# Two more weight tiles sent, rounded and multiplied in column halves; a table sent later; rotation angles on GpSimd

## The chip, the cores and the metric

The kernel runs on the 8 cores of one Trainium2 chip. Each core has a matrix engine (TensorE, PE in the rows), a vector engine (VectorE, DVE), an activation engine (ScalarE, ACT), GpSimd (POOL) and SyncE (SP), which here only issues transfers. The cores do not talk to each other. The metric is the device time in microseconds of the slowest core, as the median of several executions.

## The reference

One encoder block on 2048 tokens of width 1024, in float32, cut here to what the change touches:

```
h    = rmsnorm(x, mix_norm_w)
proj = h @ w_in                       # q, k, v, gate (512 columns each), conv a, b
ang  = positions * ROPE_THETA ** (-arange(64) / 64)
q, k = rotary(q, cos(ang), sin(ang)), rotary(k, ...) * 128 ** -0.5
lg   = log_sigmoid(ret_decay)         # decay rates of 4 heads, forward and backward
y_ret  = silu(gate) * groupnorm(retention(q, k, v, lg))
y_conv = silu(layernorm(depthwise_conv(a * sigmoid(b))))
x = x + concat(y_ret, y_conv) @ w_out
x = x + cross_attention(rmsnorm(x), rmsnorm(mem))
x = x + square(relu(rmsnorm(x) @ w_ff1)) @ w_ff2
out = rmsnorm(x)
```

The rotation needs the sine and cosine of `ang`, which is first brought into the range from -pi to pi.

## The kernel before

Each core owns 256 tokens and, for the retention's state, also computes the keys and values of the 1792 others. All weights go through the core as 128 tiles of 128 partitions x 1024 columns (512 KB), in ten slots of `wraw`. A product with float32 accuracy is made of three products of the fast float32 form: ScalarE rounds a tile into its high part `whi` (line 954, `split_high`; the row gain of the norm is multiplied in), VectorE (line 1234, `split_low`) or GpSimd (line 443) makes the rest, the low part, in place of the raw tile, and TensorE multiplies high by high, low activations by high weights, and high activations by low weights. The activations are split the same way: for the mixing projections `xth_hi` is rounded by ScalarE (line 970) and `xth_lo` made by GpSimd (line 389).

The program is written as one instruction stream per engine, in a fixed order, and the streams meet only at semaphores. Nothing is reordered at run time. `w_full` says that a tile has landed, `w_hi` and `w_lo` count rounded high and low parts, `w_used` counts tiles that TensorE is done with, and releases their slots.

The beginning concerns us. SP issues the transfers in this order: `first` (8 norm columns and the first 128 rows of the transposed activations), tile 0 in two halves of 512 columns, then for k = 1 to 7 the activations of step k (144 KB) and tile k, with `table` (156 KB: norm columns, convolution taps, decay logits, rotary frequencies, positions, distances) behind tile 1; then tiles 8 and 9, the core's own rows `x_own`, the edge rows, and further tiles as slots come free. Tiles 0 to 7 hold the columns of q and of the gate; tiles 8 to 15 those of the convolution group; 16 to 23 those of k and v.

TensorE first runs 14 matmuls on a tile of ones (line 523), then tile 0 in column halves, each as soon as its high part is there (lines 529 and 532, low parts at 536). Tiles 1 to 7 go through `tokens_by_columns`: it waits for the whole high part, runs 8 matmuls (line 479), waits for the low part and runs 4 more (line 486). A `turn` (lines 548 and 550), ahead of tile 11, moves the row factors into PSUM; it needs the statistics of the core's own rows and the first eviction of q (line 996).

VectorE has in its stream, between the low parts of tiles 1 to 7, nine small steps for the decay rates (`decays`) and eight steps for the rotation angles: a copy of the positions, their product with the frequencies, the number of turns by adding and taking away a large constant, three subtractions of parts of 2 pi, a clamp, and the absolute value (line 1295). ScalarE makes sine and cosine from them only after it has rounded tile 23.

ScalarE's stream opens with a small transfer of 8 bytes per partition out of the weight tiles into `touch`, on its own queue.

## Time and profile before

| | |
|---|---|
| Median of 3 executions | 582.4 us (582.05 to 582.41) |
| The profiled execution | 582.52 us, of which the span of the slowest core (core 6) is 580.7 us |
| Spans of the eight cores | 579.2 to 580.7 us |
| TensorE busy | 572.5 us, 99% of the span |
| VectorE, ScalarE, GpSimd busy | 412.2 (71%), 268.0 (46%), 220.8 us (38%) |
| Read from HBM | 87.46 MB |

The span runs from the first to the last instruction of a core; the time of an execution also holds what lies around it. Busy time of TensorE is modelled, since matmuls are pipelined: where one row follows the next without a gap, the pace is read from the difference of their starts. A row such as `x8` stands for eight merged instructions, and the brackets at its end name the idle time ahead of them and what ended it.

### The profile page before, as it was taken

Reading aid. Unit: us, or ns where it says so; the run is one execution under the profiler, and the core shown is the slowest. Engines: PE = TensorE matmul, PEld = TensorE weight load, DVE = VectorE, ACT = ScalarE, POOL = GpSimd, SP = SyncE. Lnnn points to the kernel's source line nnn. Section 1 sums busy time; section 2 is a strip of 40 time slices with the busy share of each in tenths; the row PEclk is TensorE's granted clock in tenths of the full one; section 3 lists DMA queues with packets and bytes.
Section 4 is the critical chain, followed back from the end, with each engine's and each line's share of the span. In section 5 each row is a group of like instructions: output and inputs, shape, how many; then the busy total and the mean of one; then the engine's idle time right before and its main releaser. Section 6 shows DMA issues by size and latency. Waiting matters only on the chain.

```text
span 580.7 us, 8215 instructions; the slowest of 8 cores (579.2 to 580.7 us)
## 1 busy us (share of the span) xinstructions
PE 572.5 (99%) x3304; PEld 499.7 (86%) x3304; DVE 412.2 (71%) x619; ACT 268.0 (46%) x414; POOL 220.8 (38%) x121
## 2 busy tenths in 40 slices
PE   8999999999999999999999999999999999999996
PEld 6799888888888888889988998889998988989975
DVE  3979948999999523755963777546796595695773
ACT  4889744111112212826352965445647156164253
POOL 3300055422224432339581033200663472562553
PEclk9999999999999999999999999999999999999999
DMA  8998301122232142487295543445555555555501
GB/s 226 327 334 267 109 1 72 73 73 73 75 142 74 74 144 73 164 183 271 74 284 186 178 149 110 144 146 182 182 189 185 196 188 184 182 185 183 176 1 73
DMA packets 25861, 89.04 MB, mean 153 GB/s; under 512 B 3008, under 2 KB 4288, under 8 KB 25696
## 3 DMA queue, kind: packets, MB, share of 16 engines
q1 hardware_dynamic: 25536, 88.32, 46.3%
q8 instruction: 26, 0.43, 0.3%
q10 hardware_dynamic: 288, 0.20, 0.1%
q14 instruction: 11, 0.09, 0.1%
HBM read 87.46 MB, written 1.05 MB: 152 GB/s over the span
## 4 chain that ended last, share of the span: by engine, by line
PE 96%; DMA 2%; ACT 1%; SPq 1%; DVE 0%; issue 0%; DVEq 0%
PE ps L479 18%; PE ps L608 18%; PE ps L486 9%; PE ps L610 9%; PE ps L892 5%; PE ps L899 5%; PE ps L893 5%; PE ps L499 4%; PE ps L505 4%; PE ps L500 4%; PE ps L577 3%; PE ps L627 2%; PE ps L928 2%; DMA wraw<-in_tiles 2%; PE ps L581 1%; PE ps L865 1%
## 5 line engine op out<-in xcount | busy, mean ns | idle before, releaser
L443 POOL TENSOR_TENSOR wraw_r<-wraw,whi 128x1024 fp32r<-128x1024 f32 x48 | 127.3, 2670 | 162.7 <-ACT whi L954 162.7
L608 PE MATMUL ps<-whi,chunk_reg_r 128*128 128x512 f32 x448 | 123.8, 398 | 0.0
L608 PEld LDWEIGHTS ps<-whi,chunk_reg_r 128*128 128x128 f32 x448 | 83.1, 188 | 19.5
L1234 DVE SCALAR_TENSOR_TENSOR wraw_r<-wraw,table,whi 128x512 fp32r<-128x512 f32 x80 | 91.9, 1217 | 4.8 <-ACT whi L954 4.7
L954 ACT ACTIVATE whi<-wraw 128x1024 fp32r<-128x1024 f32 x64 | 65.2, 1057 | 11.8 <-DMA wraw<-in_tiles 11.7
L610 PE MATMUL ps<-wraw_r,chunk_reg_r 128*128 128x512 f32 x224 | 70.4, 395 | 0.0
L1016 ACT ACTIVATE chunk_reg_r<-chunk_reg 128x1024 fp32r<-128x1024 f32 x14 | 14.8, 1059 | 104.4 <-DMA chunk_reg<-in_xt_rest 104.4
L892 PE MATMUL ps<-rope_reg_r,whi 128*128 128x256 f32 x256 | 62.1, 281 | 0.2 <-DVE rope_reg_r L1527 0.2
L893 PE MATMUL ps<-rope_reg_r,whi 128*128 128x256 f32 x256 | 62.0, 281 | 0.0
L397 POOL TENSOR_TENSOR rope_reg<-rope_reg 128x512 f32<-128x512 f32 x16 | 20.8, 1297 | 99.8 <-DVE rope_reg L1360 99.8
L479 PE MATMUL ps<-whi,chunk_reg_r 128*128 128x512 f32 x224 | 56.8, 395 | 0.0
L1393 DVE SCALAR_TENSOR_TENSOR acc_reg<-own_reg,table,acc_reg 128x256 f32<-128x256 f32 x120 | 56.4, 543 | 0.0
L610 PEld LDWEIGHTS ps<-wraw_r,chunk_reg_r 128*128 128x128 f32 x224 | 42.0, 187 | 10.3
L954 ACT ACTIVATE whi<-wraw,table 128x512 fp32r<-128x512 f32 x80 | 50.2, 716 | 0.0
L479 PEld LDWEIGHTS ps<-whi,chunk_reg_r 128*128 128x128 f32 x224 | 41.5, 188 | 9.6
L892 PEld LDWEIGHTS ps<-rope_reg_r,whi 128*128 128x128 f32 x256 | 48.2, 188 | 0.7 <-issue 0.4
L893 PEld LDWEIGHTS ps<-rope_reg_r,whi 128*128 128x128 f32 x256 | 48.3, 188 | 0.3
L1181 ACT ACTIVATE acc_reg<-ps 128x512 f32<-128x512 f32 x16 | 8.7, 596 | 81.8 <-PE ps L899 81.8
L1234 DVE SCALAR_TENSOR_TENSOR wraw_r<-wraw,first,whi 128x512 fp32r<-128x512 f32 (+1 forms) x33 | 32.2, 1016 | 11.3 <-ACT whi L954 11.0
L393 POOL TENSOR_TENSOR chunk_reg_r<-chunk_reg,chunk_reg_r 128x1024 fp32r<-128x1024 f32 x14 | 35.2, 2511 | 11.9 <-ACT chunk_reg_r L1016 11.9
L1617 DVE TENSOR_TENSOR acc_reg<-acc_reg 128x512 f32<-128x512 f32 x16 | 10.4, 689 | 41.0 <-ACT acc_reg L1181 41.0
L1356 DVE TENSOR_TENSOR rope_reg<-ps,rope_reg 128x512 f32<-128x512 f32 x14 | 9.7, 692 | 36.6 <-PE ps L610 36.3
(275 smaller groups left out, 1136.2 us busy)
## 6 DMA issues: line engine op xcount, KB each, us to landing
wraw<-in_tiles SPq DMA_DIRECT2D x127, 512.0 KB, 3.6
chunk_reg<-in_xt_rest SPq DMA_DIRECT2D x14, 512.0 KB, 4.6
rope_reg<-in_x_rest SPq DMA_DIRECT2D x14, 512.0 KB, 5.6
res<-in_x_own SPq DMA_DIRECT2D x2, 512.0 KB, 14.4
own_reg<-in_mem_t SPq DMA_DIRECT2D x1, 1024.0 KB, 8.9
rope_reg<-in_mem SPq DMA_DIRECT2D x2, 512.0 KB, 3.2
own_reg<-in_xt_halo SPq DMA_DIRECT2D x7, 144.0 KB, 8.9
wraw<-in_tile_first SPq DMA_DIRECT2D x2, 256.0 KB, 5.0
```

The lines of the kernel that those rows point to most:

```text
L393: pool.tensor_tensor(xc_lo[r % 2], xc_raw[r % 2], xc_hi[r % 2], ALU.subtract).then_inc(xc_l, 1)
L443: pool.tensor_tensor(wlo[:, s, :], wraw[:, s, :], whi[:, s, :], ALU.subtract).then_inc(w_lo_pool, 1)
L479: mm(ps[:, banks[n_cols * t + c], :], x, whi[:, s, cut], start=(first and a == 0 and opening), stop=False)
L486: ins = mm(ps[:, banks[n_cols * t + c], :], hi(k, t), wlo[:, s, cut], start=False, stop=(last and a == len(ks) - 1))
L608: mm(ps[:, pair + c, :], x, whi[:, s, 512 * c:512 * c + 512], start=(k == 0 and opening), stop=False)
L610: ins = mm(ps[:, pair + c, :], high, wlo[:, s, 512 * c:512 * c + 512], start=False, stop=(k == KT - 1))
L892: mm(block(m), w, act_hi[:, k, :], start=(k == 0 and m % 2 == 0), stop=False, skip_group_check=True)
L893: mm(block(m), w, act_lo[:, k, :], start=False, stop=False, skip_group_check=True)
L899: ins = mm(block(m), w, act_hi[:, k, :], start=False, stop=(k == KT - 1), skip_group_check=True)
L954: act.activation(whi[:, s, cut], wraw[:, s, cut], ACT.Copy, scale=scale).then_inc(w_hi, 1)
L1234: dve.scalar_tensor_tensor(out=wlo[:, s, cut], in0=wraw[:, s, cut], scalar=norm_col(c), in1=whi[:, s, cut], op0=ALU.mult, op1=ALU.subtract ...
L1393: ins = dve.scalar_tensor_tensor(out=acc[:, c, :], in0=src, scalar=w, in1=acc[:, c, :], op0=ALU.mult, op1=ALU.add)
```

## The change

The transfers of tiles 1 and 2 are cut into halves of 512 columns with a semaphore each, like those of tile 0; ScalarE and VectorE round them in halves; TensorE takes tiles 0 to 2 by one loop over halves. The table is issued behind tile 7. The decay logits move from the table into the `first` transfer, so the decay steps no longer need the table. The `touch` transfer and the two waits tied to it and to the table on ScalarE are gone. The rotation angles, all but the absolute value, are made by GpSimd behind its last `xth_lo`; as it takes a multiply and an add as two steps, they use a spare piece of the region that chunk 1 of the other tokens is loaded into, so SP waits for the angles ahead of that load.

```diff
 def tile_halves(i):
-    if i == 0:
-        return [C_MIX, C_MIX]
+    if i < 3:
+        return [C_MIX + i, C_MIX + i]
...
-        first = alloc("first", [P, KT + W])
-        dec, freq = table[:, B_DEC:B_DEC + 8], table[:, B_FREQ:B_FREQ + HALF]
+        first = alloc("first", [P, KT + W + 8])
+        dec, freq = first[:, KT + W:KT + W + 8], table[:, B_FREQ:B_FREQ + HALF]
...
             for k in range(1, KT):
                 load_xth(k)
-                load_tile(QG + k)
-                if k == 1:
-                    sp.dma_start(table[:, :], d["table"]).then_inc(cols_in, 16)
+                if k < 3:
+                    sp.dma_start(wraw[:, k, 0:512], d["tiles"][k - 1][:, 0:512]).then_inc(w_first[k], 16)
+                    sp.dma_start(wraw[:, k, 512:1024], d["tiles"][k - 1][:, 512:1024]).then_inc(w_full[k], 16)
+                else:
+                    load_tile(QG + k)
+            sp.dma_start(table[:, :], d["table"]).then_inc(cols_in, 16)
...
             for i in range(KV + 2, XK):
                 load_tile(i)
+            sp.wait_ge(tab, 11)
             load_chunk(1)
...
+            def angles():                      # GpSimd
+                n_pos = RC + TT
+                off = view(chunk_reg, 3072, n_pos, HALF)
+                def step(ins, n):
+                    ins.then_inc(tab, 1)
+                    pool.wait_ge(tab, n)
+                pool.wait_ge(cols_in, 16)
+                step(pool.tensor_copy(pos_f[:, :], pos_i[:, :]), 1)
+                step(pool.tensor_tensor(ang, ..., ALU.mult), 2)
+                step(pool.tensor_scalar(turns, ang, float(1 / (2 * np.pi)), MAGIC, ALU.mult, ALU.add), 3)
+                step(pool.tensor_scalar(turns, turns, -MAGIC, None, ALU.add), 4)
+                for m, part in enumerate(TWO_PI_PARTS):
+                    step(pool.tensor_scalar(off, turns, -part, None, ALU.mult), 5 + 2 * m)
+                    step(pool.tensor_tensor(ang, ang, off, ALU.add), 6 + 2 * m)
+                step(pool.tensor_scalar(ang, ang, 3.1415925, -3.1415925, ALU.min, ALU.max), 11)
...
-            for c in range(2):                 # TensorE, tile 0
...
-            for k in range(1, KT):
+            for k in range(3):
+                for c in range(2):
+                    cut = slice(512 * c, 512 * c + 512)
+                    pe.wait_ge(w_hi, 2 * k + c + 1)
+                    for t in range(TT):
+                        mm(..., own_hi(k, t), whi[:, k, cut], start=(k == 0), stop=False)
+                    pe.wait_ge(xth_l, k + 1)
+                    for t in range(TT):
+                        mm(..., own_lo(k, t), whi[:, k, cut], start=False, stop=False)
+                for c in range(2):
+                    pe.wait_ge(w_lo, 2 * k + c + 1)
+                    for t in range(TT):
+                        ins = mm(..., own_hi(k, t), wlo[:, k, 512 * c:512 * c + 512], start=False, stop=False)
+                ins.then_inc(w_used, 1)
+            for k in range(3, KT):
                 tokens_by_columns(QG + k, [k], (4, 6, 5, 7), own_hi, own_lo, 2, False, k == KT - 1, ...)
...
-            act.dma_start(touch[:, :], d["tiles"][0][:, 0:2]).then_inc(touched, 16)
...
-                    act.wait_ge(cols_in, 16)
...
-            act.wait_ge(touched, 16)
...
-            split_low(0, 1)                    # VectorE
-            dve.wait_ge(cols_in, 16)
-            decays(0, 1)
...
+            dve.wait_ge(xth_in[0], 16)
+            decays(0, 1)
+            split_low(0, 1, 2, 3)
+            decays(1, 2)
+            split_low(4, 5, 6, 7)
+            dve.wait_ge(cols_in, 16)
             decays(2, 6)
             split_low(8, 9, 10)
             decays(6, 9)
...
-            split_low(17, 18, 19)
+            split_low(17, 18)
+            dve.wait_ge(tab, 11)
+            dve.scalar_tensor_tensor(out=turns, in0=ang, scalar=-1.0, in1=ang, op0=ALU.mult, op1=ALU.max).then_inc(tab_abs, 1)
+            split_low(19)
```

The order of SP's transfers at the start, before:

```order
L316 DMA first<-in_first 128x296
L317 DMA wraw<-in_tile_first 128x512
L318 DMA wraw<-in_tile_first 128x512
L303 DMA own_reg<-in_xt_halo 128x288
L300 DMA wraw<-in_tiles 128x1024
L323 DMA table<-in_table 128x312
L303 DMA own_reg<-in_xt_halo 128x288
L300 DMA wraw<-in_tiles 128x1024
```

and in the changed kernel:

```order
L314 DMA first<-in_first 128x304
L315 DMA wraw<-in_tile_first 128x512
L316 DMA wraw<-in_tile_first 128x512
L301 DMA own_reg<-in_xt_halo 128x288
L320 DMA wraw<-in_tiles 128x512
L321 DMA wraw<-in_tiles 128x512
L301 DMA own_reg<-in_xt_halo 128x288
L320 DMA wraw<-in_tiles 128x512
L321 DMA wraw<-in_tiles 128x512
```

Tiles 1 and 2 are two transfers each, and the table no longer stands ahead of the activations and the weights of step 2.

On TensorE, from the matmuls on ones to the end of tile 2, before:

```order
L523 MATMUL ps<-ones 128x128 x14
L529 MATMUL ps<-whi,own_reg_r 128x512 x2
L532 MATMUL ps<-whi,own_reg_r 128x512 x2
L529 MATMUL ps<-whi,own_reg_r 128x512 x2
L532 MATMUL ps<-whi,own_reg_r 128x512 x2
L536 MATMUL ps<-wraw_r,own_reg_r 128x512 x4
L479 MATMUL ps<-whi,own_reg_r 128x512 x8
L486 MATMUL ps<-wraw_r,own_reg_r 128x512 x4
L479 MATMUL ps<-whi,own_reg_r 128x512 x8
L486 MATMUL ps<-wraw_r,own_reg_r 128x512 x4
```

and tiles 1 and 2 in the changed kernel:

```order
L555 MATMUL ps<-whi,own_reg_r 128x512 x2
L558 MATMUL ps<-whi,own_reg_r 128x512 x2
L555 MATMUL ps<-whi,own_reg_r 128x512 x2
L558 MATMUL ps<-whi,own_reg_r 128x512 x2
L562 MATMUL ps<-wraw_r,own_reg_r 128x512 x4
L555 MATMUL ps<-whi,own_reg_r 128x512 x2
L558 MATMUL ps<-whi,own_reg_r 128x512 x2
L555 MATMUL ps<-whi,own_reg_r 128x512 x2
L558 MATMUL ps<-whi,own_reg_r 128x512 x2
L562 MATMUL ps<-wraw_r,own_reg_r 128x512 x4
```

The number of matmuls is the same; in a tile the four that need the first column half now stand ahead of the four that need the second.

On VectorE the low parts of the first tiles, before (`lg` are the decay steps, `pos_f` and `rope_reg` the angles):

```order
L1234 SCALAR_TENSOR_TENSOR wraw_r<-wraw,first,whi 128x512 x2
L1234 SCALAR_TENSOR_TENSOR wraw_r<-wraw,first,whi 128x1024
L1255 SCALAR_TENSOR_TENSOR lg<-table 128x8
L1279 CAST pos_f<-table 128x16
L1280 TENSOR_TENSOR rope_reg<-pos_f,table 128x1024
L1234 SCALAR_TENSOR_TENSOR wraw_r<-wraw,first,whi 128x1024
L1257 TENSOR_SCALAR lg<-lg 128x8
L1284 TENSOR_SCALAR rope_reg<-rope_reg 128x1024
L1234 SCALAR_TENSOR_TENSOR wraw_r<-wraw,first,whi 128x1024
```

and in the changed kernel:

```order
L1278 SCALAR_TENSOR_TENSOR lg<-first 128x8
L1257 SCALAR_TENSOR_TENSOR wraw_r<-wraw,first,whi 128x512 x6
L1257 SCALAR_TENSOR_TENSOR wraw_r<-wraw,first,whi 128x1024
L1280 TENSOR_SCALAR lg<-lg 128x8
L1257 SCALAR_TENSOR_TENSOR wraw_r<-wraw,first,whi 128x1024 x4
```

The angle steps are gone from between the low parts; they now stand in GpSimd's stream.

## Rows read from the trace of the kernel before

**Rows 1.** waits of TensorE, core 6 (waiting line, released by: us, times, longest)

```profile
PE ps L479 <- ACT whi L954: 1.4, 2, 1.1
```

**Rows 2.** timeline of TensorE, core 6 (start us, us, instructions, idle before)

```profile
1.09 6.15 PE L523 MATMUL ps<-ones 128*128 128x128 f32 x28 [1.09 <-POOL ones L372]
7.00 0.71 PE L529 MATMUL ps<-whi,own_reg_r 128*128 128x512 f32 x2
...
11.42 2.13 PE L479 MATMUL ps<-whi,own_reg_r 128*128 128x512 f32 x8 [1.11 <-ACT whi L954]
...
14.73 2.13 PE L479 MATMUL ps<-whi,own_reg_r 128*128 128x512 f32 x8 [0.24 <-ACT whi L954]
...
17.63 2.03 PE L479 MATMUL ps<-whi,own_reg_r 128*128 128x512 f32 x8
...
25.41 1.20 PE L486 MATMUL ps<-wraw_r,own_reg_r 128*128 128x512 f32 x4
...
32.05 0.29 PE L499 MATMUL ps<-own_reg_r,whi 128*128 128x288 f32 x1
...
41.61 0.60 PE L548 MATMUL ps<-ident,rope_reg 128*128 128x128 f32 x4
```

**Rows 3.** timeline of TensorE, core 6, later tiles

```profile
44.91 1.23 PE L505 MATMUL ps<-own_reg_r,wraw_r 128*128 128x288 f32 x8
...
66.22 1.09 PE L581 MATMUL ps<-wraw_r,own_reg_r 128*128 128x512 f32 x4
...
69.02 1.09 PE L581 MATMUL ps<-wraw_r,own_reg_r 128*128 128x512 f32 x4
```

**Rows 4.** spans and clocks of the cores, one of them

```profile
core 4: 579.2 us, clock 0.998
```

**Rows 5.** timeline of TensorE, core 4, its tile 3

```profile
16.54 2.03 PE L479 MATMUL ps<-whi,own_reg_r 128*128 128x512 f32 x8
```

**Rows 6.** timeline of ScalarE, core 6, high parts of tiles 0 to 3

```profile
5.47 0.72 ACT L954 ACTIVATE whi<-wraw,first 128x512 fp32r<-128x512 f32 x1 [1.92 <-DMA wraw<-in_tile_first]
7.40 0.72 ACT L954 ACTIVATE whi<-wraw,first 128x512 fp32r<-128x512 f32 x1 [1.20 <-DMA wraw<-in_tile_first]
...
10.22 1.15 ACT L954 ACTIVATE whi<-wraw,first 128x1024 fp32r<-128x1024 f32 x1 [1.64 <-DMA wraw<-in_tiles]
...
13.52 1.15 ACT L954 ACTIVATE whi<-wraw,first 128x1024 fp32r<-128x1024 f32 x1 [1.52 <-DMA wraw<-in_tiles]
...
15.16 1.15 ACT L954 ACTIVATE whi<-wraw,first 128x1024 fp32r<-128x1024 f32 x1
```

**Rows 7.** stretches of 1 us, core 6 (last columns: granted clock, DMA share, GB/s)

```profile
4.00:5.00 1.00, 1.00 (x7) 1.00 (x6) 0.00 (x0) 0.00 (x0) 0.43 (x1) 1.00 0.44 18
...
10.00:11.00 1.00, 0.31 (x2) 0.00 (x0) 0.00 (x0) 0.78 (x1) 0.00 (x0) 1.00 1.08 283
```

**Rows 8.** timeline of VectorE, core 6, low parts of tiles 3 and 5

```profile
18.20 1.28 DVE L1234 SCALAR_TENSOR_TENSOR wraw_r<-wraw,first,whi 128x1024 fp32r<-128x1024 f32 x1
...
23.62 1.74 DVE L1234 SCALAR_TENSOR_TENSOR wraw_r<-wraw,first,whi 128x1024 fp32r<-128x1024 f32 x1
```

**Rows 9.** timeline of VectorE, core 6, low parts of tiles 17 to 19

```profile
57.63 3.67 DVE L1234 SCALAR_TENSOR_TENSOR wraw_r<-wraw,first,whi 128x1024 fp32r<-128x1024 f32 x3
```

**Rows 10.** timeline of ScalarE, core 6, row squares, then the evictions

```profile
30.67 1.06 ACT L966 ACTIVATE rope_reg<-res 128x1024 f32<-128x1024 f32 x1 [2.69 <-DMA res<-in_x_own]
...
38.95 1.09 ACT L996 ACTIVATE own_reg<-ps 128x512 f32<-128x512 f32 x2 [0.46 <-DVE r_edge L1298]
...
41.35 1.27 ACT L998 ACTIVATE gate_reg<-ps,r_own 128x512 f32<-128x512 f32 x2
```

**Rows 11.** timeline of GpSimd, core 6, its last work before 70 us

```profile
23.47 0.81 POOL L389 TENSOR_TENSOR own_reg_r<-own_reg,own_reg_r 128x288 fp32r<-128x288 f32 x1 [0.97 <-ACT own_reg_r L970]
```

**Rows 12.** instructions of line 393 (duration ns min, median, max)

```profile
L393 POOL TENSOR_TENSOR chunk_reg_r<-chunk_reg,chunk_reg_r x14: 2390/2408/3382, 74.2 to 235.9; 128x1024 fp32r<-128x1024 f32 x14
```

**Rows 13.** groups of GpSimd (count, busy us, mean ns)

```profile
L379 POOL IOTA state_reg<- 128x512 f32 x1 | 0.6, 563 | 0.0
```

More of the change, by code:

```diff
@@ L39 @@
 N_COLS = C_TAP + CT * TAPS
-B_DEC = N_COLS
-B_FREQ = B_DEC + 8
+B_FREQ = N_COLS
 B_POS = B_FREQ + HALF
@@ L152, in norm_col @@
             return (first if c < KT else table)[:, c:c + 1]
-        touch = alloc("touch", [P, 2])
         whi = alloc("whi", [P, SLOTS, 1024], F32R)
@@ L244, in build @@
         cols_in, x_own_in, mt_in, gn_in, fin_in = (sem(n) for n in ("cols_in", "x_own_in", "mt_in", "gn_in", "fin_in"))
-        w_first, touched = sem("w_first"), sem("touched")
+        w_first = [sem(f"w_first{i}") for i in range(3)]
         xth_in = [sem(f"xth_in{k}") for k in range(KT)]
@@ L1293, in _ @@
             decays(6, 9)
-            step(tab, dve.tensor_scalar(ang, ang, 3.1415925, -3.1415925, ALU.min, ALU.max), 8)
-            dve.scalar_tensor_tensor(out=turns, in0=ang, scalar=-1.0, in1=ang, op0=ALU.mult, op1=ALU.max).then_inc(tab_abs, 1)
             dve.wait_ge(own_sd, 2)
@@ L1756, in with_table @@
     over = lambda v: np.broadcast_to(v, (P, v.shape[1]))
-    parts = [shared["cols"], over(shared["decay"]), over(shared["rope_freq"]), own["pos"].view(np.float32),
+    parts = [shared["cols"], over(shared["rope_freq"]), own["pos"].view(np.float32),
              own["dist"].reshape(P, 2 * RC), own["side"].reshape(P, 2 * RC)]
-    both = {**shared, **own, "table": np.concatenate(parts, 1), "first": np.concatenate([shared["cols"][:, 0:KT], own["xt_first"]], 1)}
+    both = {**shared, **own, "table": np.concatenate(parts, 1), "first": np.concatenate([shared["cols"][:, 0:KT], own["xt_first"], over(shared["decay"])], 1)}
     return {n: v for n, v in both.items() if n not in ("cols", "decay", "rope_freq", "pos", "dist", "side", "xt_first")}
```

38 lines of the change are left out of this document (10 added, 28 removed).

## The prediction

> **What bounds the kernel now.** I read the page's busy shares first: TensorE is busy 99% of the span, so a microsecond counts only where it is a microsecond of TensorE. Next the waits of TensorE: apart from the opening wait of 1.1 us for the constants and two of 0.2 us, the whole list is line 479 waiting twice for ScalarE's high parts, 1.4 us [rows 1]. The timeline puts both waits ahead of weight tiles 1 and 2 [rows 2]. From tile 3 on there is none that the profile names. A tile of 12 matmuls of 512 columns takes 69.02 - 66.22 = 2.80 us when nothing stops it [rows 3], 0.233 us a matmul. From 11.42 to 17.63, tiles 1 and 2 took 6.21 us for 5.60 us of work, and the idle before 11.42 was 1.11 us [rows 2]: 0.61 + 1.11 = 1.72 us lost before tile 3 starts. From 17.63 to 32.05 five tiles took 14.42 us against 14.00: another 0.42 us that no wait row names. One piece of it shows: the low parts of tile 5 start at 25.41 [rows 2], just behind VectorE's low part, 23.62 + 1.74 = 25.36 [rows 8].
>
> The start of tile 3 carries through to the end: on core 6 the span is 580.7 and tile 3 starts at 17.63 [rows 2], 563.1 apart; on core 4 it is 579.2 - 16.54 = 562.7 [rows 4, 5]. So what is won before tile 3 should be won at the end, unless something tied to the transfers and not to TensorE comes late in between. The granted clock is 1.00 in the idle stretch too [rows 7], which is the 2.4 GHz level, so the clock has nothing to give back.
>
> What makes tiles 1 and 2 late is arrival: ScalarE waits for the transfer, and starts tile 1 at 10.22 and tile 2 at 13.52, each with 1.5 us or more of idle time that a DMA ended [rows 6]. The rings are full (share 1.08 at 283 GB/s in the idle stretch, [rows 7]), so order and bytes decide, and not the issuing.
>
> **The change, part by part (core 6, the slowest).**
>
> Halves of tile 1. Tile 0 ends on TensorE at 11.42 - 1.11 = 10.31, and nothing here changes that: its first matmul, at 7.00, runs behind the warm-up (ends 7.24) and not behind the data (5.47 + 0.72 = 6.19) [rows 2, 6]. Tile 1 landed at 10.22. Its first half, 262 KB earlier at 283 GB/s, lands 0.9 us sooner, at 9.3; rounding a half takes 0.72 [rows 6], so it is ready at 10.0, before 10.31. The second half is ready at 10.22 + 0.72 = 10.94, and is wanted four matmuls after the start, at 11.24. Tile 1 then runs from 10.31 to 13.11: no wait. The low halves, one VectorE half each behind that, are wanted from 12.2.
>
> Table behind tile 7. 160 KB leave the queue ahead of tile 2: at about 300 GB/s 0.5 us. Tile 2 lands at 13.0 instead of 13.5, its first half at 12.1, ready at 12.8 before 13.11; the second ready at 13.7, wanted at 14.0. Tile 2 ends at 15.91. Tile 3 showed no DMA wait at 15.16 [rows 6], so it had landed by then; 0.5 less plus 1.15 of rounding gives 15.8 at the latest. Tile 3 starts at 15.91 instead of 17.63: **1.72 us** won. The covers here are thin, 0.1 to 0.3 us; if one is gone, its miss comes off the gain one to one. Two more issues on SP cost nothing, since tile 3's data lie in the full rings long after their issue.
>
> Angles off VectorE. Eight steps leave its queue between low parts of tiles 1 to 7 and ahead of the row statistics, and the decay rates no longer wait for the table. The low parts of tiles 3 to 7 should follow their high parts at once. Of the hidden 0.42 us I count **0.3 us**, between 0 and 0.42.
>
> Angles on GpSimd. Its last xth_lo ends at 24.3 and then nothing is queued until 70 us [rows 11]. New are four two-input steps of 128x1024 (2.39 to 3.38 us each, [rows 12]), six one-input steps and a small copy. No row shows a one-input arithmetic step there: the iota of 512 elements gives 2 x 0.56 = 1.1 us as the low end [rows 13], the slowest two-input step 3.4 us as the high end; I take 1.5 us, nearer to the iota. The sum is 4 x 2.4 + 6 x 1.5 + 0.3 = 19 us, ends 17 and 34: done at 43, at most at 59. Waiting for it are SP's load of chunk 1 with tiles 24 and 25 behind it (chunk 1 is rounded only near 69 us), and VectorE ahead of tile 19. VectorE comes there at about 60 - 2 = 58 [rows 9], and TensorE wants tile 19's low parts at 69.02 - 2 = 67 [rows 3]; behind the wait stand one 1.2 us step and one low part. Nothing, then, unless GpSimd ends past 64.
>
> Sharing. A VectorE low part of 1024 took 1.28 us alone and 1.74 us beside GpSimd [rows 8]. With GpSimd busy from 24 to about 45 us, some 15 us of VectorE's two-input work stretches by a third, 5 us; about four angle steps left the same stretch, each a pass over 1024 elements like a low part, which is as much. I count nothing, with 0.5 us as the high end. The Trainium skill (GPSIMD Engine Reference, Specifications) says that GpSimd shares its SBUF interfaces with VectorE and contends with instructions that have two SBUF inputs. By that rule the move costs where VectorE is late, and not where it waits for TensorE; the trace's two rows agree on the contention.
>
> Data that are tied to the transfers. The row squares start when x_own lands, 30.67 [rows 10]; the same bytes stand ahead of it as before. Without VectorE's 0.46 us of wait the q evictions start at 38.5, the first ends near 39.1; TensorE's turn, 41.61 before [rows 2], comes at 39.6. The gates end at 42.62 - 0.46 = 42.2 [rows 10], the two high halves of tile 12 at 43.5; it starts at 44.91 + 1.07 - 2.0 = 44.0 [rows 3]. Both hold by 0.5 us, so nothing is counted, and this caps the gain near 2.5 us. ScalarE's small "touch" transfer goes too; I count nothing for it, from 0 to the 1 us of the dip below.
>
> **Sum.** 1.72 + 0.3 = 2.0 us, less 0.1 because another core may then be the slowest: 1.9. The profiled execution took 582.52 us (span 580.7, the rest lies around it) and gives 580.6; the median of the three runs is 582.4, 0.1 lower: **580.5 us**. With all of 1.72 + 0.42 it is 580.2; differences under 0.2% (1.2 us, bound at 581.2) can't be told from none.
>
> **Rivals.**
> A. The halves don't land apart, or the touch was of use. In full rings the two halves may complete almost together. Then tile 1's first half is ready at 10.22 + 0.72 = 10.9, tile 2's at 13.7, tile 2 ends at 16.5 and tile 3 starts 1.1 us sooner than now: 581.3. Much the same, 581.5, comes out if the first reads of in_tiles stall as the first ones of in_tile_first did, 18 GB/s in one whole microsecond [rows 7]: a gain of 1.9 - 1.0. For it: that dip. Against it: on core 6 the two halves of tile 0 did arrive 1.9 us apart.
> B. Slower: small transfers are slow ones. The two 256 KB halves of tile 0 started ScalarE 7.40 - 5.47 = 1.93 us apart [rows 6], where 283 GB/s gives 0.93. If the halves of tiles 1 and 2 all move at that pace, four times 1.0 us are added: tile 3 lands at 14.7 + 4.0 = 18.7, is ready at 19.8 and starts 2.2 us later than now: 584.6. It decides from about 0.5 us per half, where tile 3 is ready at 17.8. Against it: the dip at 4 to 5 us belongs to the very first reads, and the 144 KB pieces between tiles go along at about 300 GB/s. The Trainium skill (DMA: Bandwidth & Descriptors, Rules for kernel authors) asks for 1 MiB or more per DMA, which speaks against halves. By the rule the change loses in the transfers what it wins in the overlap; full rings with 512 KB tiles at 283 GB/s do not settle it, because the rule is about transfers one by one.
> C. No gain: VectorE, slowed by GpSimd, or the row statistics come late and TensorE gives the gain back before 60 us: 582.0 to 582.6. For it: 0.5 us of cover at two places. Against it: those covers grow by what VectorE no longer does.
>
> **How the numbers follow.** Forecast 0.73 (its own range 580.0 to 581.2), A 0.16, C 0.07, B 0.04. The range takes A whole and stops short of C's far end: 579.9 to 582.0. Faster by over 0.2% has the forecast and a third of A: 0.78; the same, the rest of A with C: 0.18; slower: 0.04.
>
> **What would show it.** In the profile after: TensorE's waits for high parts ahead of tiles 1 and 2 gone or under 0.2 us; tile 3 starting near 15.9 and not 17.6; span minus that start still near 563, or 0.3 less; the two halves of a tile starting on ScalarE some 0.9 us apart. GpSimd's angle steps end between 41 and 59 us, with no wait of TensorE behind them. Wrong would be a DMA wait ahead of tile 3's rounding that ends past 15, or a new TensorE wait at the turn (near 40), at tile 12 (44) or at tile 19 (65).

## The result, and the profile after

The changed kernel takes 584.06 us (median of 22 runs), the kernel before 583.35 us beside it. The ratio is 1.0017, with a 95% interval from 1.0011 to 1.0023: slower by 1.0 us by the ratio, where 1.9 us less was forecast. Of the 3.6 us between the forecast of 580.5 and the measured time, 0.95 belong to the starting point: the three executions known before had a median of 582.4, all 22 have 583.35. Some executions of every kernel have the cores of one die at a lower granted clock throughout and are several per cent longer; the ratios and the medians of the experiments leave such executions out, the mean spans such cores. The profiled execution has a span of 582.3 us on its slowest core.

The page after, its span and busy times:

```profile
span 582.3 us, 8217 instructions; the slowest of 8 cores (580.9 to 582.3 us)
PE 572.1 (98%) x3304; PEld 499.3 (86%) x3304; DVE 412.6 (71%) x613; ACT 268.5 (46%) x416; POOL 248.2 (43%) x132
PE 89%; DVE 3%; DMA 3%; SPq 2%; ACT 2%; issue 1%; DVEq 0%; ACTq 0%
```

VectorE lost eight steps and is as busy as before; GpSimd has 27 us more. The last line, the chain by engine, now runs through VectorE and DMA for 3% each (before: 0% and 2%).

Core 3 shows the front of the program at its best. TensorE's waits there, then its timeline:

```profile
PE ps L529 <- DVE wraw_r L1257: 1.8, 3, 0.8
...
PE ps L555 <- ACT whi L980: 0.3, 1, 0.3
```

```profile
12.15 0.73 PE L555 MATMUL ps<-whi,own_reg_r 128*128 128x512 f32 x2 [0.32 <-ACT whi L980]
...
15.04 2.03 PE L503 MATMUL ps<-whi,own_reg_r 128*128 128x512 f32 x8
...
38.55 1.32 PE L529 MATMUL ps<-own_reg_r,wraw_r 128*128 128x288 f32 x8 [0.84 <-DVE wraw_r L1257]
...
53.74 1.33 PE L529 MATMUL ps<-own_reg_r,wraw_r 128*128 128x288 f32 x8 [0.62 <-DVE wraw_r L1257]
...
57.49 1.33 PE L529 MATMUL ps<-own_reg_r,wraw_r 128*128 128x288 f32 x8 [0.30 <-DVE wraw_r L1257]
```

Before, this core waited 0.54 and 0.56 us for ScalarE ahead of tiles 1 and 2 and started tile 3 at 17.06; now one wait of 0.3 is left, and tile 3 starts at 15.04. In their place stand three waits for VectorE's low parts (line 1257), of tiles 10, 14 and 15. Core 6, the slowest in both profiles and the one that the forecast was worked out for, gained much less ahead of tile 3: it waits 0.91 us in tile 0 and 0.97 ahead of tile 1 and starts tile 3 at 17.09, against 17.63 in [rows 2].

```profile
8.28 0.73 PE L555 MATMUL ps<-whi,own_reg_r 128*128 128x512 f32 x2 [0.91 <-ACT whi L980]
...
11.39 0.73 PE L555 MATMUL ps<-whi,own_reg_r 128*128 128x512 f32 x2 [0.97 <-ACT whi L980]
```

Core 0 lost at the front. It waited 1.91 us ahead of tile 1, and behind that wait TensorE's granted clock was 0.51 for 3 us, near its 1.2 GHz level: 9 matmuls in these 3 us, against 6 in the single us before them at 1.00 (2.4 GHz). Tile 3 starts at 18.88 there, 1.4 us later than before (17.49). Its wait, and a later stretch (columns: busy time of PE, PEld, DVE, ACT, POOL with counts, granted clock, DMA share, GB/s):

```profile
11.63 0.73 PE L555 MATMUL ps<-whi,own_reg_r 128*128 128x512 f32 x2 [1.91 <-ACT whi L980]
```

```profile
13.00:16.00 3.00, 3.00 (x9) 2.34 (x8) 1.71 (x4) 2.55 (x6) 1.86 (x2) 0.51 1.00 321
```

Cut at five marks, every profile of this study shows where time goes. The "turn" is where TensorE turns the row factors, between tiles 10 and 11 (41.61 in [rows 2]); tile 16 comes behind the last gate tile. Values are medians over the eight cores of one profiled execution, in us, so a row need not add up exactly. The last column is the mean span over the executions, of the cores whose mean granted clock was at least 0.996; one core's span scatters by 0.45 to 0.6 us around it in nearly all kernels.

| kernel | tile 3 starts | 3 to 8 | 8 to turn | turn to 16 | 16 to end | span | mean span (cores) |
|---|---|---|---|---|---|---|---|
| before | 17.10 | 14.21 | 9.57 | 17.14 | 521.96 | 580.1 | 580.27 (164) |
| after | 15.66 | 14.00 | 10.88 | 18.65 | 522.38 | 581.6 | 581.49 (150) |
| a_touch | 15.73 | 14.01 | 11.05 | 18.66 | 522.09 | 581.5 | 581.48 (62) |
| a_dve | 15.71 | 14.00 | 10.59 | 17.22 | 522.38 | 580.1 | 580.08 (68) |
| a_dve_touch | 15.54 | 14.00 | 10.63 | 17.23 | 521.96 | 579.8 | 579.96 (47) |
| b_pool | 17.03 | 14.00 | 9.57 | 17.93 | 522.11 | 581.0 | 581.02 (68) |
| b_notouch | 17.02 | 14.03 | 9.57 | 17.14 | 522.25 | 580.2 | 580.33 (78) |
| b_halves | 16.59 | 14.34 | 9.57 | 17.14 | 521.99 | 579.9 | 579.87 (90) |
| a_late | 15.97 | 14.00 | 9.58 | 17.14 | 522.46 | 579.3 | 579.22 (90) |
| a_late_whole | 16.82 | 14.00 | 9.57 | 17.14 | 522.00 | 579.9 | 579.46 (40) |
| a_late2 | 16.17 | 14.00 | 9.57 | 17.14 | 522.09 | 579.0 | 579.02 (87) |
| a_late2_notouch | 15.39 | 14.00 | 9.58 | 17.15 | 522.28 | 578.9 | 579.07 (48) |
| d_one | 16.34 | 14.00 | 10.67 | 18.03 | 522.64 | 582.2 | 581.92 (26) |
| d_two | 16.12 | 14.02 | 18.93 | 17.14 | 521.96 | 588.2 | 588.23 (4) |

The last column leaves out cores with a mean clock just below that, nearly all between 0.990 and 0.995. In the profiles TensorE's clock fell on these for some us behind a wait, so they belong to the price of a kernel, and the slowest core is often one of them. With them before has 580.36, after 581.53, a_dve 580.36 (14 of its 82 cores are such, 18 of 168 in after), d_one 581.98 and d_two 589.27 (28 of its 32); every other mean rises by 0.16 at most.

The first two rows of the table tell the change: 1.44 + 0.21 us won before tile 8, and 1.31 (before the turn), 1.51 (before tile 16) and 0.42 (the end) given back: -1.65 + 3.24 = 1.6 us more, against 1.5 between the two spans, and 1.2 between the means over many executions. Core 0, whose tile 3 starts last of all, lost nothing between tiles 8 and 16 (9.57 and 17.14, as before): on it TensorE came late enough for VectorE.

GpSimd and VectorE of core 6 show why. GpSimd's angle steps:

```profile
26.26 1.92 POOL L404 TENSOR_TENSOR rope_reg<-pos_f,table 128x1024 f32<-128x1024 f32 x1
28.27 1.05 POOL L406 TENSOR_SCALAR rope_reg<-rope_reg 128x1024 f32<-128x1024 f32 x1
29.41 3.11 POOL L407 TENSOR_SCALAR rope_reg<-rope_reg 128x1024 f32<-128x1024 f32 x1
32.60 2.78 POOL L409 TENSOR_SCALAR chunk_reg<-rope_reg 128x1024 f32<-128x1024 f32 x1
35.46 2.40 POOL L410 TENSOR_TENSOR rope_reg<-rope_reg,chunk_reg 128x1024 f32<-128x1024 f32 x1
37.95 3.09 POOL L409 TENSOR_SCALAR chunk_reg<-rope_reg 128x1024 f32<-128x1024 f32 x1
41.12 3.69 POOL L410 TENSOR_TENSOR rope_reg<-rope_reg,chunk_reg 128x1024 f32<-128x1024 f32 x1
...
47.76 3.31 POOL L410 TENSOR_TENSOR rope_reg<-rope_reg,chunk_reg 128x1024 f32<-128x1024 f32 x1
51.16 1.10 POOL L411 TENSOR_SCALAR rope_reg<-rope_reg 128x1024 f32<-128x1024 f32 x1
```

and VectorE beside them:

```profile
26.68 1.52 DVE L1288 TENSOR_TENSOR lg<-lg 128x8 f32<-128x8 f32 x1
...
35.76 4.09 DVE L1257 SCALAR_TENSOR_TENSOR wraw_r<-wraw,first,whi 128x512 fp32r<-128x512 f32 x2 [3.14 <-ACT whi L980]
...
41.15 1.40 DVE L1257 SCALAR_TENSOR_TENSOR wraw_r<-wraw,first,whi 128x512 fp32r<-128x512 f32 x2
...
48.40 0.41 DVE L1317 TENSOR_SCALAR state_reg<-state_reg 128x512 f32<-128x512 f32 x1
48.84 2.51 DVE L1318 TENSOR_SCALAR state_reg<-state_reg 128x512 f32<-128x512 f32 x1
```

A step on eight columns takes 1.52 us, where the one of its form in the kernel before, at 30.83, took 0.17. The same two halves take 1.40 at 41.15 and 4.09 at 35.76. Of two like steps on 512 columns one takes 0.41 and the next 2.51. This is no slowing by a share of bandwidth: some instructions go at full speed and others are longer by a lump, of 1.3 to 2.1 us in the three clearest cases, each while one of GpSimd's two-input steps (lines 404 and 410) is under way. Nor does VectorE always lose: the pair at 41.15 keeps its 1.40, and there GpSimd's step beside it (41.12) is the long one, 3.69 us against 2.40. Smaller lumps fall beside its one-input steps, as d_one below shows. The pair at 35.76 is tile 10's low part; behind it come the row factors, and for them ScalarE waits with the q evictions:

```profile
31.54 1.06 ACT L991 ACTIVATE rope_reg<-res 128x1024 f32<-128x1024 f32 x1 [1.47 <-DMA res<-in_x_own]
...
40.63 1.09 ACT L1019 ACTIVATE own_reg<-ps 128x512 f32<-128x512 f32 x2 [1.26 <-DVE r_edge L1308]
```

Against [rows 10], x_own landed 0.9 us later on this core and the wait for VectorE grew from 0.46 to 1.26: the evictions start at 40.63 instead of 38.95.

### The profile page after: what moved, and what is told of

It is laid out like the page before. It is cut to its first block, busy times and chain, and to the rows that moved or that the text cites. A ratio compares the mean times of both kernels' runs of the same rounds, so it can differ in the third digit from the quotient of the medians.

```text
span 582.3 us, 8217 instructions; the slowest of 8 cores (580.9 to 582.3 us)
## 1 busy us (share of the span) xinstructions
PE 572.1 (98%) x3304; PEld 499.3 (86%) x3304; DVE 412.6 (71%) x613; ACT 268.5 (46%) x416; POOL 248.2 (43%) x132
## 3 DMA queue, kind: packets, MB, share of 16 engines
HBM read 87.46 MB, written 1.05 MB: 152 GB/s over the span
## 4 chain that ended last, share of the span: by engine, by line
PE 89%; DVE 3%; DMA 3%; SPq 2%; ACT 2%; issue 1%; DVEq 0%; ACTq 0%
PE ps L634 18%; PE ps L503 16%; PE ps L636 9%; PE ps L510 8%; PE ps L918 5%; PE ps L925 5%; PE ps L919 5%; PE ps L529 3%; DMA res<-in_x_own 3%; PE ps L524 3%; PE ps L523 3%; PE ps L603 3%; PE ps L653 2%; PE ps L954 2%; DVE wraw_r L1257 2%; PE ps L607 1%
## 5 line engine op out<-in xcount | busy, mean ns | idle before, releaser
L636 PEld LDWEIGHTS ps<-wraw_r,chunk_reg_r 128*128 128x128 f32 x224 | 42.0, 187 | 10.2
L1257 DVE SCALAR_TENSOR_TENSOR wraw_r<-wraw,first,whi 128x512 fp32r<-128x512 f32 (+1 forms) x35 | 37.0, 1095 | 15.7 <-ACT whi L980 15.7
L925 PE MATMUL ps<-rope_reg_r,wraw_r 128*128 128x256 f32 x256 | 35.5, 281 | 0.0
```

The costliest lines, as they stand in the source:

```text
L636: ins = mm(ps[:, pair + c, :], high, wlo[:, s, 512 * c:512 * c + 512], start=False, stop=(k == KT - 1))
L925: ins = mm(block(m), w, act_hi[:, k, :], start=False, stop=(k == KT - 1), skip_group_check=True)
L1257: dve.scalar_tensor_tensor(out=wlo[:, s, cut], in0=wraw[:, s, cut], scalar=norm_col(c), in1=whi[:, s, cut], op0=ALU.mult, op1=ALU.subtract ...
```

## The experiments

Theory H (holding): an instruction of VectorE can be held until one of GpSimd is through, in lumps and not by a share, and VectorE is late at the turn and at tiles 14 and 15. Rival T: the transfers (x_own lands near 30.4) cap the turn near 40, whatever VectorE does. Rival U: the lost touch transfer costs the time. The expectations below call them G, R and Q. Names beginning with a are the changed kernel with an edit, with b the kernel before with one.

**a_dve: the angle steps back on VectorE**, behind the low parts of tiles 7 to 10; none on GpSimd.

```
-            angles()                         # GpSimd
+            <steps 1, 2> split_low(8) <steps 3, 4> split_low(9)
+            <three reduction steps> split_low(10) decays(6, 9) <clamp, absolute value>
```

> The changed kernel with one part undone: the eight angle steps are back on VectorE, now behind the low parts of tiles 7, 8 and 9, and GpSimd has none. Theory G (GpSimd's angle steps and VectorE's two-input instructions hold each other up between 25 and 52 us, which loses 2.2 to 2.7 us of TensorE between tiles 8 and 16): that loss goes, and 1.2 to 1.6 us under the kernel before are left, near 0.9975 of it. Rival R (the row statistics come late because of the order of the transfers, whoever makes the angles): it stays 1 us above before, 1.0017.

Measured: 583.89 us, ratio 1.0010 [0.9999, 1.0021], no clear difference from before and far from the 0.9975 expected; mean core span 580.08, 1.4 us below after (1.2 with the cores whose clock fell). From the turn to tile 16 the 1.4 us are gone (17.22). From tile 8 to the turn nothing came back (10.59). So GpSimd's work is what TensorE pays for behind the turn. The turn stays open: either T, or VectorE is late there for a new reason.

**a_touch: the touch transfer back.**

```
+            act.dma_start(touch[:, :], d["tiles"][0][:, 0:2]).then_inc(touched, 16)
...
+            act.wait_ge(touched, 16)
```

> The changed kernel with the small transfer on ScalarE's queue put back. Theory Q (the first transfer that ScalarE's queue issues takes 1.1 us longer to issue, 1.47 instead of 0.36 us; without the small one at the start it is the last output, and 0.3 to 0.4 us of that end up in the time): 0.3 to 0.4 us under the changed kernel, ratio to before 1.0011. Rival: the small transfer does nothing, 1.0017; or it warmed the weights' first reads, then tile 1 comes earlier too and it is 0.5 us or more.

Measured: ratio 1.0022 [1.0009, 1.0036], mean span 581.48 against 581.49. The end is 0.3 shorter, the mean the same. U falls.

**a_dve_touch: both edits.**

> The changed kernel with the angle steps on VectorE and the small transfer back on ScalarE's queue. By G and Q together 1.6 to 2.0 us under the kernel before, 0.9970. If G holds and Q does not: as a_dve. If neither: 1.0017.

Measured: too few executions for a ratio. 47 cores have a mean of 579.96, 0.3 under before where 1.6 to 2.0 were expected; turn and tile 16 lie as in a_dve, and the end is back at 521.96.

**b_pool: the kernel before, with only the angles moved to GpSimd.**

```
+            angles()                         # GpSimd, behind the last xth_lo
-            <eight angle steps among split_low(0) to split_low(10)>
+            split_low(17, 18); wait tab 11; <absolute value>; split_low(19)
```

> The kernel before with one part of the change alone: the angles on GpSimd behind its last xth_lo; tiles, table and the small transfer as before. Theory G: the hidden 0.4 us of VectorE's lateness at tiles 3 to 7 goes, and 1.5 to 2.7 us come between tiles 8 and 16; 1 to 2 us slower, 1.002 to 1.0035. Rival R: no loss there, 0.3 us faster or the same, 0.9995 to 1.000.

Measured: 583.84 us, ratio 1.0014 [1.0004, 1.0024], mean span 581.02 against 580.27. This part alone makes the old kernel slower by 0.8 us, less than the 1 to 2 expected. It takes the 0.2 us between tiles 3 and 8 away, as forecast, and adds 0.8 between the turn and tile 16. Tile 8 starts 1.4 us later here than in the changed kernel, and on six of the eight cores the way to the turn is not lengthened: what VectorE does late there has slack.

**b_notouch: the kernel before without the touch.**

> The kernel before without ScalarE's small touch transfer at the start (and its wait), nothing else changed. Theory (the tail): the touch was the first transfer that ScalarE's queue issues; without it the first is the output transfer at the very end, whose issue took 1.47 us in the changed kernel against 0.36 before, so the last 522 us (from tile 16 to the end) are 0.3 to 0.5 longer and nothing else moves: the mean span of an undisturbed core goes from 580.3 to 580.6-580.8. Rival (the touch warms the rings): the opening is slower as well, tile 0 or tile 1 landing later, and tile 3 starts up to 1 us later than the 16.5 to 17.6 of before: 581.3 or more. Rival (no use at all): nothing moves, 580.3.

Measured: ratio 1.0007 [0.9998, 1.0017], mean span 580.33 against 580.25 for before beside it. No effect that can be told, and tile 3 starts where it did.

**b_halves: the kernel before, with only tiles 1 and 2 in halves.**

```
-    if i == 0:
+    if i < 3:
         return [C_MIX + i, C_MIX + i]
...
-                load_tile(QG + k)
+                if k < 3:
+                    sp.dma_start(wraw[:, k, 0:512], ...); sp.dma_start(wraw[:, k, 512:1024], ...)
```

> The kernel before with one part of the change alone: weight tiles 1 and 2 sent, rounded and multiplied in column halves. Table, rotation angles, touch and everything else as before. Theory (front is good, what it wins must pass the turn after tile 10): tile 3 starts 1.0 to 1.7 us sooner than before, the five tiles behind it still take 14.0 to 14.4, the turn comes at 39.6 to 40.6 instead of 40.4 to 41.6 because the row statistics hang on x_own landing near 30.4, so part of the gain is lost there; from the turn to tile 16 17.15 as before. Mean span 579.2 to 579.8 against 580.3. Rival (halves bring nothing, all of the front's gain is the table's): tile 3 at the times of before, span 580.3. Rival (small transfers cost): tile 3 later, span over 581.

Measured: 582.46 us, ratio 0.9986 [0.9977, 0.9995], mean span 579.87: 0.4 us faster than before. This is a real gain, but not the 1.1 us that the wait of [rows 1] promised. Added up over the ScalarE waits of each core, before has 1.23 us ahead of tile 3 (0.6 to 1.7) and this kernel 0.74 (0 to 1.5): the halves end the waits on some cores, and on others tile 1 lands late and they still stand.

**a_late: the angles on VectorE where it is idle**, with the touch. Steps 1 to 5 among the low parts of tiles 8 and 9, the other reduction steps behind the row factors and tile 13, clamp and absolute value behind tile 16.

```
             split_low(9)
+            part_step(0)
             split_low(10)
             decays(6, 9)
...
+            part_step(1)
             split_low(12, 13)
+            part_step(2)
...
             split_low(15, 16)
+            <clamp, absolute value>
```

> The changed kernel with the touch back, and the rotation angles on VectorE again (none on GpSimd) but placed where it is idle: the multiply by the frequencies, the rounding to whole turns and the first part of the reduction among the low parts of tiles 8 and 9, the second and third part behind the row factors and tile 13, the clamp and the absolute value behind tile 16. Theory (order on VectorE, not the transfers, holds the turn): low part of tile 10 follows its high part at 35.2, the row factors are done by 38.1, TensorE turns at 38.6 to 39.3 (a start of tile 8 at 29.2 to 29.8 plus 9.6), tile 16 starts 17.2 later at 55.9 to 56.5, the rest takes 521.95: mean span 578.1 to 578.7, 1.5 to 2 us better than before, and the ratio under 0.998. Rival (the transfers hold it): x_own lands near 30.4 whatever VectorE does, the squares and the root end at 37.1, and the turn stays at 40.0 or later, span 579.5 to 580.

Measured: 581.49 us, ratio 0.9973 [0.9963, 0.9982], mean span 579.22. From tile 8 to the turn 9.58, from the turn to tile 16 17.14: both as before the change. The turn came at 39.2 to 39.8 on six cores (median of the eight 39.55). T falls as it was put: x_own lands where it did (median 30.65, against 30.30 before and 30.43 after), and the turn is not capped at 40. A cap by this transfer does exist, but lower. On core 4, the earliest, ScalarE can start the row squares only at 30.72, rounds tiles 10 and 11 behind them, and the turn comes 8.44 us after that start, 10.1 us from tile 8 and not 9.57:

```profile
30.72 1.06 ACT L971 ACTIVATE rope_reg<-res 128x1024 f32<-128x1024 f32 x1 [2.25 <-DMA res<-in_x_own]
```

```profile
39.16 0.68 PE L553 MATMUL ps<-ident,rope_reg 128*128 128x128 f32 x4
```

Cores 1 and 4 of a_late2_notouch have 8.45 us there too. In the changed kernel x_own lands at 30.34 on core 3, so the transfer would allow its turn at 38.8; TensorE would be there at 38.61, and it came at 40.01. The transfer can account for 0.2 of these 1.4 us. In a_dve VectorE was late for its own order (three reduction steps in front of tile 10's low part, two more steps behind it). The mean span missed my 578.1 to 578.7, since tile 3 started at 16.0 and not at 15.2 to 15.8, and since tile 17's low part, behind clamp and absolute value, held TensorE on the earliest cores (core 4):

```profile
61.62 1.20 PE L586 MATMUL ps<-wraw_r,own_reg_r 128*128 128x512 f32 x4 [0.41 <-DVE wraw_r L1238]
```

**a_late_whole: a_late with tiles 1 and 2 whole.**

> As a_late, but weight tiles 1 and 2 whole, as in the kernel before (table behind tile 7 and decay rates in the first transfer stay). Theory: what remains of the front's gain is the table's 0.5 us in the transfers and the low parts that no longer wait for angle steps: TensorE waits again ahead of tiles 1 and 2 (0.5 to 1.1 us each on the late cores), tile 3 starts 1.0 to 1.5 us later than in a_late, and all of it arrives at the end: mean span 1.0 to 1.5 above a_late, 579.2 to 579.9. Rival (turn held by the transfers): the turn is where it is in a_late, and the spans agree within 0.3.

Measured: too few executions for a ratio; the mean span of 40 cores is 579.46, 0.24 above a_late, where I expected 1.0 to 1.5. Tile 3 starts 0.85 later in the profiles, of which a_late gives 0.5 back at the end. Halves are worth 0.2 to 0.4 us by this pair and by b_halves. The larger part of what a_late wins over before (580.27 - 579.46 = 0.8) is in what this kernel keeps: the table behind tile 7, the early decay rates and the order on VectorE. No run tells these three apart.

**a_late2: clamp and absolute value behind tile 20's low part.**

```
             split_low(15, 16)
-            <clamp, absolute value>
...
             split_low(20)
+            <clamp, absolute value>
```

> a_late with its last two angle steps (clamp and absolute value, 1.9 us of VectorE) moved from behind the low part of tile 16 to behind that of tile 20. In a_late these two steps made the low part of tile 17 late: TensorE waited 0.41 us there on core 4, 0.30 on core 6, on the cores that reach tile 16 before 56.8. Theory: that wait goes, tile 20's low part is wanted some 5 us after it is made, so nothing takes its place: from the start of tile 16 to the issue of the output 518.9 on every core (a_late 518.9 to 519.55), the mean span of an undisturbed core falls by 0.2 to 0.4, to 578.8 to 579.0. Rival: the cores that are early meet another wait (a transfer) and the mean stays at 579.2.

Measured: 581.67 us, ratio 0.9978 [0.9968, 0.9988], mean span 579.02, 0.2 below a_late; the two ratios can't be told apart. From the start of tile 16 to the issue of the output it takes 518.86 to 518.90 on all eight cores (a_late: up to 519.55), so the wait at tile 17 is gone. This version beats both kernels: 1.3 us below before, 2.5 below after. TensorE's named waits on its core 4 are down to the opening one and two late in the program:

```profile
PE ps L526 <- POOL ones L375: 1.1, 1, 1.1
PE ps L897 <- DVE rope_reg_r L1537: 0.2, 1, 0.2
PE ps L933 <- issue: 0.2, 1, 0.2
```

**a_late2_notouch: a_late2 without the touch.**

> a_late2 without the touch transfer (as the changed kernel has none). Theory 1 (the long issue of the last output transfer, 1.3 to 1.6 us, belongs to the changed kernel without a touch, whatever the angles do): it comes back here, and the span grows by 0.3 over a_late2, all of it behind the issue of the output. Theory 2 (it came from something else, since the kernel before without its touch issued in 0.38): issue 0.35 to 0.4 and the same span as a_late2 within 0.2.

Measured: 581.50 us, ratio 0.9972 [0.9960, 0.9983], mean span 579.07 against 579.02. The long issue came back on all eight cores (1.29 to 1.53 us), so it belongs to the changed kernel without a touch and not to the angles. The last stretch is 0.2 us longer in the table; the mean span doesn't show it.

**d_one and d_two: a_late2, with eight idle steps of 128x1024 on GpSimd from about 25 us on.** They work on a scratch tile for which only the load of chunk 1 waits, and the streams of the other engines are the same.

```
+            for m in range(8):
+                pool.wait_ge(dum, m + 1)
+                pool.tensor_scalar(off, off, 1.0, None, ALU.mult).then_inc(dum, 1)     # d_one
+                pool.tensor_tensor(off, off, off, ALU.add).then_inc(dum, 1)            # d_two
```

> a_late2 with eight one-input steps of 128x1024 on GpSimd that nothing but the load of chunk 1 waits for (multiply of a scratch tile by 1), from about 25 us on; VectorE, ScalarE and TensorE do what they do in a_late2. It measures what one-input work on GpSimd costs VectorE. Theory (the engines hold each other for whole instructions, whichever form GpSimd's has): VectorE instructions in 25 to 45 us are drawn out by 0.8 to 2 us each, GpSimd's steps take 1.05 alone and near 3 beside VectorE, and TensorE's turn and the way from the turn to tile 16 are longer by 0.5 to 1.5 us: span 579.3 to 580.3. Rival (only two-input steps contend): GpSimd's steps take 1.05 to 1.1 each, done by 35, and the span is that of a_late2.

> The same with eight two-input steps (the scratch tile added to itself) in place of the one-input ones. Theory (whole instructions held): each takes 2.4 to 3.4 us, so GpSimd is busy from 25 to about 49, VectorE's instructions beside it take up to 2.6 us instead of 0.7, and the span is 1 to 2 us over a_late2: 580 to 581. Rival (my prediction's view: a third more on VectorE's two-input work, hidden in its idle time): less than 0.3 us over a_late2.

Measured: d_one ratio 1.0029 [1.0015, 1.0043], mean span 581.92: 2.9 us over a_late2, twice the most that H expected, from work that TensorE does not wait for. d_two ratio 1.0163 [1.0150, 1.0176], median span 588.2 in the profile: 9.2 us over a_late2, and 10.2 by the means with all cores, where H expected 1 to 2. Part of that is the clock. Core 4 of d_two needs 20.96 us from tile 8 to the turn instead of 9.57; 7.3 of the 11.4 us more are waits for VectorE, and the granted clock was 0.64 on average from 36 to 48 us, at the end of the first wait and behind it. Its TensorE waits and this stretch, then GpSimd and VectorE:

```profile
PE ps L515 <- DVE wraw_r L1245: 7.3, 2, 5.2
```

```profile
36.00:48.00 12.00, 8.18 (x37) 7.95 (x38) 11.86 (x10) 2.95 (x5) 7.86 (x4) 0.64 0.80 260
```

```profile
26.19 17.90 POOL L399 TENSOR_TENSOR chunk_reg<-chunk_reg 128x1024 f32<-128x1024 f32 x8
```

```profile
30.35 2.80 DVE L1294 TENSOR_TENSOR rope_reg<-pos_f,table 128x1024 f32<-128x1024 f32 x1
33.18 4.56 DVE L1245 SCALAR_TENSOR_TENSOR wraw_r<-wraw,first,whi 128x512 fp32r<-128x512 f32 x2
37.66 2.38 DVE L1301 TENSOR_SCALAR rope_reg<-rope_reg 128x1024 f32<-128x1024 f32 x1
40.08 2.26 DVE L1302 TENSOR_SCALAR rope_reg<-rope_reg 128x1024 f32<-128x1024 f32 x1
```

The same steps in a_late2, core 4:

```profile
27.02 1.22 DVE L1287 TENSOR_TENSOR rope_reg<-pos_f,table 128x1024 f32<-128x1024 f32 x1
28.28 1.42 DVE L1238 SCALAR_TENSOR_TENSOR wraw_r<-wraw,first,whi 128x512 fp32r<-128x512 f32 x2
29.62 0.68 DVE L1294 TENSOR_SCALAR rope_reg<-rope_reg 128x1024 f32<-128x1024 f32 x1
30.34 0.69 DVE L1295 TENSOR_SCALAR rope_reg<-rope_reg 128x1024 f32<-128x1024 f32 x1
```

Eight two-input steps back to back take 17.90 / 8 = 2.24 us each, and every VectorE instruction of 512 or more columns that runs beside them is about 1.6 us longer, whether it takes 0.68, 0.71 or 1.22 alone (2.38 - 0.69, 4.56 / 2 - 0.71, 2.80 - 1.22). Of the steps on 8 or 16 columns there, two are longer (1.89 and 1.51 instead of 0.17) and three are not. The one-input steps of d_one take 3.25 us each, and VectorE loses 0.5 to 0.9 us on some of its instructions:

```profile
25.20 25.97 POOL L399 TENSOR_SCALAR chunk_reg<-chunk_reg 128x1024 f32<-128x1024 f32 x8
```

```profile
34.36 2.06 DVE L1298 SCALAR_TENSOR_TENSOR rope_reg<-rope_reg 128x1024 f32<-128x1024 f32 x1
36.46 1.41 DVE L1245 SCALAR_TENSOR_TENSOR wraw_r<-wraw,first,whi 128x512 fp32r<-128x512 f32 x2
37.79 1.00 DVE L1278 TENSOR_TENSOR lg<-lg 128x8 f32<-128x8 f32 x1
```

The totals of VectorE on the pages say the same: 410.3 us busy in a_late2, 417.3 in d_one, 422.9 in d_two, so 7.0 / 8 = 0.9 us of VectorE for each one-input step and 12.6 / 8 = 1.6 us for each two-input step. The changed kernel fits: it has 412.6 with 7.1 us of angle steps less than a_late2 (the absolute value stays on VectorE), so GpSimd's steps cost VectorE 9.4 us, about 0.9 each. The expectation for d_one had one thing wrong. It took 1.05 us to be the length of a one-input step undisturbed and 3 us one that VectorE held. But line 409 takes 2.78 at 32.60 (above), when VectorE is idle (its 3.14 us ahead of 35.76): a step with one operation is long by itself, and one with two (lines 406 and 411) takes 1.05 and 1.10.

The Trainium skill (SBUF — State Buffer, Who interferes with whom) says that the ports which GpSimd shares with VectorE are taken by an exclusive lock for a whole instruction, by whichever issues first. The lumps agree with a lock and not with a share. Their lengths, 0.9 and 1.6 us, are less than the instructions' of 3.25 and 2.24, so that a lock over all of what the profile shows as the instruction is not what is seen here. What sets the two lengths, these runs don't tell.

## Why the prediction was wrong

**Halves of tile 1, and the table behind tile 7 (1.72 us).** Right in its direction, too large for the core that it was worked out for: tile 3 starts 0.54 us sooner on core 6 and not 1.72. The median of the eight cores starts it 1.44 sooner, the best at 15.04, and core 0 starts it 1.4 later, since its clock fell behind the wait. "No wait" was wrong: all eight cores still wait, 0.3 to 1.9 us ahead of tile 3 (0.82 on average, before 1.23), cores 0 and 6 the longest. The step took the landing times of one core in one execution for those of all. On core 3 the halves of tile 1 start on ScalarE at 7.88 and 8.92, 1.04 us apart, near the 0.9 of the forecast, and on core 1 they are 1.50 apart. But on cores 0, 2, 4, 6 and 7 ScalarE rounds the two without a gap (on core 6 from 10.61 on), so the second had landed within the 0.7 us that a half takes. That is rival A's premise; it had a chance of 0.16. B's pace of 1.9 us per half is seen on no core for tile 1.

**Angles off VectorE (0.3 us).** Right: tiles 3 to 7 take 14.00 instead of 14.21 on the median core and 14.42 on core 6; b_pool shows it alone.

**Angles on GpSimd (19 us, done at 43, at most at 59).** They end at 52.3 on core 6. The one-input steps, priced at 1.5 from the iota, take 1.05 to 1.10 with two operations in them and 2.8 to 3.1 with one; the two-input ones 1.9 to 3.7. No instruction of TensorE waits for their result, as forecast.

**Sharing (5 us on VectorE, counted as nothing).** This is the step that failed. From one row (1.74 against 1.28) I made a slowing by a third and put 5 us of it into VectorE's idle time. The trace of before spoke against a share already: beside GpSimd a step on 8 columns took 0.78 us, and the like step later, with GpSimd idle, 0.17 (core 6):

```profile
16.09 0.78 DVE L1257 TENSOR_SCALAR lg<-lg 128x8 f32<-128x8 f32 x1
...
30.19 0.17 DVE L1259 TENSOR_SCALAR lg<-lg 128x8 f32<-128x8 f32 x1
```

On core 6 the measured stretch is 9 us: 1.35 on the 128x8 step, 1.6 on tiles 8 and 9, 2.7 on tile 10, 0.8 on tiles 12 and 13, 2.8 on the steps at 48 to 54. It comes in lumps, of up to 2.1 us, and a lump in front of a low part is paid by TensorE. My exchange, "about four angle steps left the same stretch", was no cover either: it set a sum against a sum, where only what stands ahead of a late low part counts. b_pool prices the step at 0.8 us on the old kernel, and a_dve at 1.4 on the new one. d_one shows both places where it is paid: with a_late2's order, which loses nothing, eight idle GpSimd steps alone lengthen the way to the turn from 9.57 to 10.67 us and that from the turn to tile 16 from 17.14 to 18.03.

**Data tied to the transfers ("both hold by 0.5 us").** This step failed with the one above. The landing of x_own caps the turn about 8.45 us later, at 39.1 for x_own at 30.67, so the cover of 0.5 us against 39.6 was there. But in the changed kernel VectorE's queue comes after that and decides when the turn is. 1.3 us are lost there. In the sum the evictions started at 38.5 "without VectorE's wait of 0.46"; but nothing took that wait away, since the low part of tile 10 stands ahead of the row factors and cannot start before ScalarE has rounded tile 10, behind the row squares. GpSimd's lumps made it 1.26. Rival C named this mechanism with 0.07; its range of 582.0 to 582.6 was still low, because it let TensorE only give back what it had won, and because it started from 582.4.

**The touch (nothing, up to 1 us).** Right in the sum: a_touch, b_notouch and a_late2_notouch differ from their partners by 0.01 to 0.08 us in the mean span. But the end of the program changed in a way I hadn't looked for. The last transfer's issue on ScalarE's queue, in after and in b_notouch (core 3):

```profile
577.63 1.47 ACTq L1231 DMA_DIRECT2D out<-rope_reg  x1
```

```profile
576.11 0.38 ACTq L1206 DMA_DIRECT2D out<-rope_reg  x1
```

Why the changed kernel without a touch has the long issue and the kernel before without a touch has not, these runs don't tell.

**What would show it.** "Wrong would be a new TensorE wait at the turn (near 40)": it stands there on cores 1 and 4, and just ahead of it, at tile 10, on cores 2, 3, 5, 6 and 7. Core 0, the latest, has neither. No wait stands at tile 12 or at tile 19.

## What to carry to other kernels

Moving an elementwise pass from VectorE to GpSimd does not take it off VectorE while both run: where VectorE's queue is full, count a lump of about 1.6 us on VectorE for each two-input step of 128x1024 and 0.9 for each one-input step (d_two and d_one), and look which VectorE instruction it falls on and who waits behind that one. Look first for stretches in which VectorE itself is idle: here its idle time between 27 and 46 us and behind tile 20 took the same work with almost no TensorE time lost between tile 8 and the output. And where an early wait is removed, follow the next engine in the chain, with its order, up to the point at which it is needed; a gain lives only as long as every later deadline moves with it.
